# A Strassen-Winograd scheme for the down projection of a transformer layer

**Trace summary.** How to read it: one execution, slowest core, us unless ns; L and a number is a source line. 1 busy time by engine, 2 the same in 40 slices (tenths; PEclk the granted TensorE clock), 3 DMA queues, 4 the chain that set the end, 5 groups by cost and what they waited for, 6 DMA issues and landing times. The chain is left out here.

```text
span 2830.8 us, 36202 instructions
## 1 busy us (share of the span) xinstructions
PE 2612.5 (92%) x13660; PEld 1769.1 (62%) x13660; DVE 1271.2 (45%) x2546; ACT 677.0 (24%) x1258; POOL 653.7 (23%) x612
## 2 busy tenths in 40 slices
PE   8999996999788897688879997899999999999999
PEld 5555555899544443355556565567888888866665
DVE  4555554565256563244310103215777877730000
ACT  2433431233245565333310003111000000000000
POOL 0101111354134442433122001013233323300000
PEclk9999997999899999899989999999999999999999
DMA  5011105011521013877632103521111111132220
GB/s 215 25 49 49 42 32 186 23 37 53 167 62 50 19 47 99 311 252 248 233 139 79 75 0 119 156 88 38 45 45 30 45 45 45 30 67 69 72 72 16
DMA packets 214426, 246.15 MB, mean 87 GB/s; under 512 B 57521, under 2 KB 156338, under 8 KB 213874
## 3 DMA queue, kind: packets, MB, share of 16 engines
q1 hardware_dynamic: 194866, 176.80, 20.0%
q0 software_dynamic: 17744, 64.10, 6.4%
q10 hardware_dynamic: 1648, 3.01, 0.3%
HBM read 210.25 MB, written 37.81 MB: 88 GB/s over the span
## 5 line engine op out<-in xcount | busy, mean ns | idle before, releaser
L3333 PE MATMUL tr_bank<-ahead_turned,ahead_main 128*128 128x272 f32 x1056 | 249.2, 392 | 0.0
L3333 PEld LDWEIGHTS tr_bank<-ahead_turned,ahead_main 128*128 128x128 f32 x1056 | 200.6, 190 | 41.5
L1105 PE MATMUL front_wide<-front_w_nat,front_x 128*128 128x512 f32 (+1 forms) x576 | 224.2, 546 | 0.0
L3174 PE MATMUL tr_bank<-tr_early 128*128 128x364 f32 (+1 forms) x672 | 205.3, 468 | 1.6 <-issue 1.6
L3174 PEld LDWEIGHTS tr_bank<-tr_early 128*128 128x128 f32 x672 | 127.5, 190 | 78.8 <-issue 2.1
L1105 PEld LDWEIGHTS front_wide<-front_w_nat,front_x 128*128 128x128 f32 x576 | 109.4, 190 | 107.5 <-issue 95.7
L3374 PE MATMUL tr_bank<-tr_early,ahead_turned 128*128 128x364 f32 (+1 forms) x528 | 161.6, 468 | 1.7 <-issue 1.7
L3374 PE MATMUL tr_bank<-tr_early,ahead_main 128*128 128x364 f32 (+1 forms) x528 | 161.5, 468 | 0.0
L1091 PE MATMUL front_acc<-front_x,front_w_c 128*128 128x364 f32 (+1 forms) x480 | 150.1, 472 | 0.0
L1874 POOL TENSOR_SCALAR pa_s_win<-pa_s_win,pa_sums 128x640 f32<-128x640 f32 (+4 forms) x64 | 104.6, 1648 | 176.1 <-DVEq L1991 176.1
L3753 DVE TENSOR_TENSOR ahead_turned<-tr_bank,tr_res 128x728 f32<-128x728 f32 x8 | 7.3, 917 | 303.8 <-PE tr_bank L3374 303.8
(11 more groups left out here) (540 smaller groups left out, 4714.4 us busy)
## 6 DMA issues: line engine op xcount, KB each, us to landing
ahead_main<-in_cache_kv SPq DMA_DIRECT2D x136, 256.0 KB, 4.1
ahead_main<-in_w_up SPq DMA_DIRECT2D x44, 512.0 KB, 4.8
ahead_main<-in_cache_kv POOLq DMA_DIRECT2D x80, 256.0 KB, 4.6
ns_last<-in_cache_kv POOLq DMA_DIRECT2D x40, 256.0 KB, 4.7
ahead_main<-in_cache_memT POOLq DMA_DIRECT2D x2, 4096.0 KB
tr_early<-in_cache_memV POOLq DMA_DIRECT2D x2, 4096.0 KB
front_w_c<-in_w_chan SPq DMA_DIRECT2D x12, 512.0 KB, 3.3
front_w_nat<-in_w_nat POOLq DMA_DIRECT2D x3, 2048.0 KB, 17.7
```

The costliest lines, as they stand in the source:

```text
L1105: mm = pe.matmul(wide[:, s, 0:b - a], x[:, k, i * P:(i + 1) * P], w_nat[:, k, a:b], start=(k == 0), stop=(k == KD - 1))
L3174: mm = pe.matmul(acc[n % 2][:, g, 0:b - a], w[:, k, c * P:(c + 1) * P], src[:, k, a:b], start=(k == 0), stop=(k == KD - 1))
L3333: mm = pe.matmul(out[:, h, :], w[:, k, :], b[:, k, cols], start=(k == 0), stop=(k == KD // 2 - 1))
```

**Timings so far.**

| quantity | value |
|---|---|
| median of 3 runs | 2828.38 us (2828.21 to 2833.24) |
| the profiled execution: its span | 2830.8 us |
| TensorE busy | 2612.5 us, 92% of the span, 13660 matmul records |
| VectorE busy | 1271.2 us, 45% |
| ScalarE busy | 677.0 us, 24% |
| GpSimd busy | 653.7 us, 23% |
| DMA moved | 246.15 MB, mean 87 GB/s |
| last matmul record of the down projection begins | 2824.7 us |

**Computes.**

```python
def _conv_ffn(x, buf, norm_w, w_up, conv_w, conv_b, w_down):
    up = _rms(x, norm_w) @ w_up
    h, buf_new = _causal_dwconv(up, buf, conv_w)
    a, u = jnp.split(h + conv_b, 2, axis=-1)
    return (jax.nn.silu(a) * u) @ w_down, buf_new      # w_down: 2816 x 1024
...
    f, ffn_buf_new = _conv_ffn(h, ffn_buf, ...)
    return h + f, ...
```

**Patch.** The down projection is split in two along the 2816 inner rows, along the 1024 outputs and along the 1088 tokens, and computed as seven products of half-size blocks by Winograd's form. The products go in the order 1, 2, 5, 3, 7, 6, 4, each in four chunks of 128 output channels; a chunk is 2 groups of 272 tokens times 11 inner rows. The sums of blocks of `gT` are made in place by VectorE, between products. The sums of blocks of `w_down` are made by GpSimd, from weights loaded anew for each product: 40 loads of 128x1408 float32 (704 KB) through six slots, in place of 8 blocks of 22 tiles. ScalarE keeps product 1, VectorE adds the other products to kept partial sums and then the residual, and ScalarE's queue loads residuals and stores `yT` in 16 half-rows. The weights come in another layout, so that each partition's 1408 values of a load lie together in memory. The loops are unrolled.

```diff
-        w_dn = [flat[:, 0:FT * P].rearrange("p (f n) -> p f n", f=FT) for flat in (flat_h, w3[:, 4 * D:4 * D + FT * P])]
+        FH, QT = FT // 2, KD // 2
+        WT = FH * P
+        w_dn = [flat_h[:, WT * n:WT * (n + 1)] for n in range(6)]
+        d_one = [ahead.main[:, HALF * c:HALF * (c + 1)] for c in range(QT)]
+        d_two = [ahead.main[:, HALF * (QT + c):HALF * (QT + c + 1)] for c in range(QT)]
+        d_both = [ahead.main[:, HALF * (2 * QT + c):HALF * (2 * QT + c + 1)] for c in range(QT)]
+        d_sum = [ahead.main[:, 6528:6528 + WT], ahead.main[:, 6528 + WT:6528 + 2 * WT], res[:, :, :].rearrange("p a n -> p (a n)")[:, 0:WT], small[:, 0:WT]]
+        d_res = [small[:, 2176 + HALF * n:2176 + HALF * (n + 1)] for n in range(2)]
+        d_y = [rbc[:, HALF * n:HALF * (n + 1)] for n in range(2)]
+        D11, D12, D21, D22 = [gT[:, FH * r:FH * (r + 1), HALF * s:HALF * (s + 1)] for r in range(2) for s in range(2)]
+        D_ORDER = (1, 2, 5, 3, 7, 6, 4)
+        D_LOADS = {1: [(0, 0)], 2: [(0, 1)], 5: [(1, 0), (1, 1)], 3: [(0, 1), (0, 0)], 7: [(0, 0), (1, 0)], 6: [(0, 0)], 4: [(1, 1)]}
+        D_WEIGHTS = [(n, c, r, q) for n in D_ORDER for c in range(QT) for r, q in D_LOADS[n]]
+        D_OUT = [(2, c, 0, 0) for c in range(QT)] + [(6, c, k, 1) for c in range(QT) for k in range(2)] + [(4, c, 1, 0) for c in range(QT)]
+
+        def d_at(n, c):
+            return QT * D_ORDER.index(n) + c
+
+        def d_load(n, c, k):
+            return [w[:2] for w in D_WEIGHTS].index((n, c)) + k
...
+        def d_bank(at):
+            at = 2 * ((len(FILLED) + at) % 4)
+            return bank[:, at:at + 2, 0:HALF // 2]
...
+                def load_dn(at):
+                    n, c, r, q = D_WEIGHTS[at]
+                    if at >= 6:
+                        was = D_WEIGHTS[at - 6]
+                        sp.wait_ge(d_done, d_at(was[0], was[1]) + 1)
+                    sp.dma_start(w_dn[at % 6], io["w_down"][q, QT * r + c]).then_inc(dn_here[at % 6], 16)
...
                 sp.wait_ge(p_done[1], FT)
-                load_dn(0, 0, 0)
-                sp.wait_ge(p_done[6], FT)
-                load_dn(1, 1, 0)
-                load_dn(1, 1, 1)
+                load_dn(0)
                 sp.wait_ge(p_done[7], FT)
-                load_dn(0, 0, 1)
-                sp.wait_ge(p_done[4], FT)
-                load_dres(0, 0)
-                load_dres(1, 1)
+                load_dn(1)
+                load_dn(2)
+                sp.wait_ge(p_done[2], FT)
+                for at in range(3, len(D_WEIGHTS)):
+                    load_dn(at)
...
+                def weights(n, c, k):
+                    at = d_load(n, c, k)
+                    pool.wait_ge(dn_here[at % 6], 16 * (at // 6 + 1))
+                    return w_dn[at % 6]
+
+                pool.wait_ge(p_done[4], FT)
+                pool.wait_ge(value_conv, FT)
+                for c in range(QT):
+                    a21, a22 = weights(5, c, 0), weights(5, c, 1)
+                    pool.tensor_tensor(d_sum[c], a21, a22, ALU.add).then_inc(ds_ready, 1)
+                for c in range(QT):
+                    a12, a11 = weights(3, c, 0), weights(3, c, 1)
+                    pool.tensor_tensor(a12, a12, a11, ALU.add)
+                    pool.drain()
+                    pool.tensor_tensor(a12, a12, d_sum[c], ALU.subtract).then_inc(dw_ready, 1)
+                for c in range(QT):
+                    a11, a21 = weights(7, c, 0), weights(7, c, 1)
+                    pool.tensor_tensor(a11, a11, a21, ALU.subtract).then_inc(dw_ready, 1)
+                for c in range(QT):
+                    a11 = weights(6, c, 0)
+                    pool.tensor_tensor(a11, d_sum[c], a11, ALU.subtract).then_inc(dw_ready, 1)
...
-                def down_chunk(n, g, fs_):
-                    lo, hi = SPLIT[g]
-                    for fi in fs_:
-                        mm = pe.matmul(acc[n][:, g, 0:hi - lo], w_dn[n][:, fi, :], gT[:, fi, lo:hi], start=(fi == 0), stop=(fi == FT - 1))
-                    return mm
...
+                def down_product(n, c, b):
+                    at = d_at(n, c)
+                    if at < 4:
+                        pe.wait_ge(p_taken[FILLED[len(FILLED) + at - 4][1]], FT)
+                    elif at < 4 + QT:
+                        pe.wait_ge(d1_kept, at - 3)
+                    else:
+                        pe.wait_ge(d_taken, at - 7)
+                    w = d_load(n, c, 0)
+                    if n == 5:
+                        pe.wait_ge(ds_ready, c + 1)
+                        flat = d_sum[c]
+                    else:
+                        flat = w_dn[w % 6]
+                        if n in (3, 7, 6):
+                            pe.wait_ge(dw_ready, QT * (3, 7, 6).index(n) + c + 1)
+                        else:
+                            pe.wait_ge(dn_here[w % 6], 16 * (w // 6 + 1))
+                    out, w = d_bank(at), flat.rearrange("p (f n) -> p f n", f=FH)
+                    for h in range(2):
+                        cols = slice(h * HALF // 2, (h + 1) * HALF // 2)
+                        for f_ in range(FH):
+                            mm = pe.matmul(out[:, h, :], w[:, f_, :], b[:, f_, cols], start=(f_ == 0), stop=(f_ == FH - 1))
+                    mm.then_inc(d_done, 1)
...
+                pe.wait_ge(y_used, FH)
+                for c in range(QT):
+                    down_product(1, c, D11)
                 pe.wait_ge(y_used, FT)
-                for g in range(3):
-                    mm = down_chunk(0, g, range(FT - 1, FT))
-                mm.then_inc(dn_summed, 1)
-                pe.wait_ge(dn_here[1], 32)
-                for g in range(3):
-                    mm = down_chunk(1, g, range(FT))
-                mm.then_inc(dn_summed, 1)
-                with pe.Fori(1, KD // 2) as i:
-                    for n in range(2):
-                        pe.wait_ge(dn_here[n], 32 * (i + 1))
-                        pe.wait_ge(bank_read, 2 * i + n - 1)
-                        for g in range(3):
-                            mm = down_chunk(n, g, range(FT))
-                        mm.then_inc(dn_summed, 1)
+                for c in range(QT):
+                    down_product(2, c, D21)
+                pe.wait_ge(dt_ready, 1)
+                for c in range(QT):
+                    down_product(5, c, D11)
+                for c in range(QT):
+                    down_product(3, c, D22)
+                pe.wait_ge(dt_ready, 2)
+                for c in range(QT):
+                    down_product(7, c, D12)
+                pe.wait_ge(dt_ready, 3)
+                for c in range(QT):
+                    down_product(6, c, D22)
+                pe.wait_ge(dt_ready, 4)
+                for c in range(QT):
+                    down_product(4, c, D21)
...
+                act.wait_ge(evicted, FT)
+                for c in range(QT):
+                    act.wait_ge(d_done, c + 1)
+                    act.activation(two(d_one[c]), d_bank(c), ACT.Copy).then_inc(d1_kept, 1)
+                for k in range(len(D_OUT)):
+                    rows_, cols = rows_of(k)
+                    act.wait_ge(dn_ready, k + 1)
+                    act.dma_start(io["yT"][rows_, cols], d_y[k % 2]).then_inc(y_out[k % 2], 16)
+                    if k + 2 < len(D_OUT):
+                        load_dres(k + 2)
...
+                def product(n, c):
+                    dve.wait_ge(d_done, d_at(n, c) + 1)
+                    return d_bank(d_at(n, c))
+
+                def store_y(k, src):
+                    dve.wait_ge(dres_here[k % 2], 16 * (k // 2 + 1))
+                    dve.wait_ge(y_out[k % 2], 16 * (k // 2 + 1))
+                    dve.tensor_tensor(d_y[k % 2], src, d_res[k % 2], ALU.add).then_inc(dn_ready, 1)
+
+                dve.wait_ge(d_done, QT)
+                dve.tensor_tensor(D11, D12, D11, ALU.subtract).then_inc(dt_ready, 1)
+                dve.wait_ge(d1_kept, QT)
+                for c in range(QT):
+                    p2 = product(2, c)
+                    dve.tensor_tensor(two(d_two[c]), p2, two(d_one[c]), ALU.add).then_inc(d_taken, 1)
+                    dve.drain()
+                    store_y(c, d_two[c])
+                dve.wait_ge(y_used, FT)
+                dve.tensor_tensor(D12, D22, D12, ALU.subtract).then_inc(dt_ready, 1)
+                for c in range(QT):
+                    p5 = product(5, c)
+                    dve.tensor_tensor(two(d_both[c]), p5, two(d_one[c]), ALU.add).then_inc(d_taken, 1)
+                dve.drain()
+                for c in range(QT):
+                    p3 = product(3, c)
+                    dve.tensor_tensor(two(d_two[c]), p3, two(d_both[c]), ALU.add).then_inc(d_taken, 1)
+                dve.tensor_tensor(D22, D22, D11, ALU.subtract).then_inc(dt_ready, 1)
+                dve.drain()
+                dve.tensor_tensor(D21, D21, D22, ALU.subtract).then_inc(dt_ready, 1)
+                for c in range(QT):
+                    p7 = product(7, c)
```

(92 more changed lines are left out.)

**Outcome.** The kernel now needs 1.4% less time.

| quantity | before | after |
|---|---|---|
| median of 4 runs each, side by side | 2830.81 us (2828.21 to 2836.38) | 2790.18 us (2786.77 to 2793.16) |
| ratio, with its 95% interval | | 0.9855 [0.9838, 0.9871] |
| profiled execution: its span | 2830.8 us | 2791.2 us |
| down projection on TensorE, records and length | 1056, 322.04 us | 1232, 282.35 us |
| from its end to the end of the span | 5.6 us | 5.4 us |

A forecast was written before the change was run, and what follows sets the result against it. The prediction took TensorE to bound the kernel's end: 2828.4 us, less 39.6 for the shorter down projection, plus 2 of stalls, gives 2790.8 us, in a range of 2786 to 2804 us.

The forecast's parts named there:

- main term: Down projection on TensorE: 1232 records at the up projection's pace take 282.4 us if nothing stalls, 39.6 us less.
- The added sums: Beside TensorE: GpSimd's twenty weight sums and VectorE's four fit into a product's 40 us, narrowly while product 7 runs.
- The 2 us of stalls: Product 3, six slots: loads and sums take 19.6 to 22.8 us against 20.2 us ahead; about 2 us allowed in all.
- the loading: Product 3's weights: 704 KB takes 6.6 us, by 4.8 us for 512 KB; two in a row 13.2 us.
- The sums themselves: GpSimd's weight sums of 1408 columns: 3.2 us each, by 2.49 us for 1088; product 3's eight take 25.6 us.
- VectorE beside GpSimd: VectorE's sums of 5984 columns: some 19 us each where they meet GpSimd's, by 1.75 us for 544.
- The start and the tail: Both ends of the down projection: start no worse, since product 1 needs only the first eleven rows; tail about the same.
- The way to the other side: Products 5, 3, 7: loading and summing take some 30 us, giving back all 39 us; about 2830 us; slower 0.04.
- Long sums on VectorE: VectorE's four sums of 5984 columns between products: 8 us each, by 0.73 us for 544.

**Why the prediction was right.**

**The main cause.** TensorE works through the end of the kernel without a pause, so its time is its columns. The change takes away one block product in eight and keeps the pace: 322.04 us of down projection became 282.35, at 229.2 ns a record, the pace of the up projection before it. That was the main term (282.4 us forecast). That it is the columns and not the new form is shown by the same form with eight products in place of seven: its stretch took 322.68 us and the kernel 0.9998 [0.9987, 1.001] of the time before.

**The added sums.** The prediction held that twenty weight sums on GpSimd and four sums of gated rows on VectorE run beside TensorE. They do, wholly: with all of them cut to one column, the stretch on TensorE stayed at 282.35 us.

**The 2 us of stalls: a size that was off.** The prediction allowed 2 us at product 3, the fourth in the order, whose weights need two loads and two sums a chunk: it put 19.6 to 22.8 us on these, where six slots give them 20.2. There was no stall. The term that was mis-sized is the loading: the prediction scaled another load's 4.8 us for 512 KB up to 6.6 us for 704 KB and put two in a row, 13.2 us. The trace has 4.3 us for one (the median) and 6.1 us for the pair, since the second is issued 0.33 us behind the first and is under way while the first lands. The trace of the kernel before held nearer rows than the one that was scaled, its own loads of `w_down` (KB of each, median us from issue to landing):

```profile
ahead_turned<-in_w_down SPq DMA_DIRECT2D x4, 1088.0 KB, 6.0
ahead_main<-in_w_down SPq DMA_DIRECT2D x4, 1088.0 KB, 5.4
...
ahead_main<-in_w_down SPq DMA_DIRECT2D x4, 320.0 KB, 6.2
ahead_turned<-in_w_down SPq DMA_DIRECT2D x4, 320.0 KB, 6.5
```

The 1088 KB, more than 704, land in less than the 6.6 us of the prediction. In most blocks the 320 KB are issued next, at most 1.8 us behind them, and together they are the 1408 KB of the pair: the last of it lands 6.2 to 6.5 us after the second issue, so at most some 8 us after the first, and not 13.2. Whether the new layout also makes a load quicker was not tested. The sums themselves came as forecast, 3.16 us each. The chain took 12.6 us, with 7.6 to spare. That its place was rightly named is shown by taking slots away: with four slots for the weights in place of six, the longest waits of TensorE, 3.8 and 2.5 us, are there, and with two slots it waits 12.4 to 13.3 us before each of product 3's chunks.

**VectorE beside GpSimd: a wrong mechanism without effect.** The prediction read 1.75 us for a sum of 544 columns beside GpSimd, against 0.73 us alone, as a pace more than halved, and so gave a sum of 5984 columns some 19 us beside GpSimd. It takes 6.4 us alone and 9.2 at worst: the two engines take turns by whole instructions, as the next section but one shows. In product 7, where the prediction saw little room for them, VectorE's two sums took 6.4 and 9.2 us.

**The start and the tail.** The prediction held the start to be no worse, since the first product needs only the first half of the gated rows, and the tail about the same. Both were too cautious. The gap of 1.7 us between the two projections is gone, but for another reason than the rows: in the kernel before, the 21 rows that the first block asks for were done at 2488.9 us, and its last weights, issued at 2494.1 us, landed 3.2 us later. TensorE waited until VectorE had taken the last product of the up projection out of PSUM and scaled it. Below, in the kernel before, are VectorE's last instruction of that and TensorE's first matmuls behind it:

```profile
2502.27 0.72 DVE L3721 TENSOR_TENSOR tr_small<-ahead_main,tr_rbc 128x544 f32<-128x544 f32 x1
...
2503.13 3.30 PE L3374 MATMUL tr_bank<-tr_early,ahead_turned 128*128 128x364 f32 x10 [1.71 <-issue]
```

VectorE ends at 2502.99 us, and TensorE begins 0.14 us later. In the changed kernel a chunk waits, of PSUM, only for its own banks, and TensorE begins at 2503.3 us, before the same instruction of VectorE:

```profile
2504.34 0.73 DVE L3790 TENSOR_TENSOR tr_small<-ahead_main,tr_rbc 128x544 f32<-128x544 f32 x1
```

The tail went from 5.6 to 5.4 us. So two small errors, stalls that did not come and a gap that closed, point the same way; by the two profiled executions the gain in the changed part is 41.7 us and not 37.6. That the median still came out within 1 us of the forecast of 2790.8 us is luck: the runs beside it of the kernel before were themselves slower than the ones that the forecast started from, 2830.81 against 2828.38 us. The medians alone cannot tell the two gains apart, since the interval of their ratio reaches from 36 to 46 us.

**The way to the other side.** The prediction saw the gain given back if loads and sums took about 30 us; they take 12.6. With two slots, where TensorE waits for them bare, the kernel took 2954.2 us: hidden or bare, the same sums and loads decide between 41 us gained and 123 us lost against the kernel before.

**What to carry to other kernels.**

Where the matrix engine runs without a pause, a product left out is worth its columns at the pace in the trace, and what it costs in sums on other engines is nothing as long as each chain of load and sum is shorter than the work that lies ahead of its use. Work out that lead in buffers: here six slots gave 20.2 us for a chain of 12.6, four gave 10.1 and cost 12.7 us, two gave none and cost 168. Take the length of the chain from the landing of the loads as they overlap, not from one load's time multiplied.

**What the runs showed of the hardware.**

**A wait of TensorE can cost twice.** The mean granted clock of TensorE was 1.00 (2.4 GHz) throughout the changed kernel's down projection. With two slots for the weights, a chunk that came after a wait of 9 to 13 us had 0.77 to 0.87 in the mean and took 11.9 to 13.4 us in place of 10.1: it began at the lower level of 1.2 GHz (0.50) and ended at 1.00, as in the chunk that began at 2705.6 us, where the clock was 0.50 up to 2710.9 us and 1.00 from 2712.3 us on. Over the stretch that added 32.6 us to 135.6 us of waits. With four slots it added 4.6 us to 8.2, most of it behind the waits of 2.5 and 3.8 us, while behind those of 0.9 and 1.0 us the clock stayed at 1.00. Whoever prices these stalls by the waits alone is a fifth to a third too low. The Trainium skill, page "TensorE: Matmul & The Clock Gate", section "HAM oscillation — how this bites in real kernels", tells of a kernel whose matmuls start throttled after each wait for a transfer; the traces with two and with four slots agree where the waits are 2.5 us and longer.

**GpSimd and VectorE take turns by whole instructions.** Timeline of the changed kernel at the start of product 7, VectorE's two sums of 5984 columns and the GpSimd sum between them:

```profile
2665.50 6.38 DVE L3844 TENSOR_TENSOR tr_early<-tr_early 128x5984 f32<-128x5984 f32 x1
2670.78 4.12 POOL L3171 TENSOR_TENSOR ahead_turned<-ahead_turned 128x1408 f32<-128x1408 f32 x1 [6.89 <-DMA ahead_turned<-in_w_down]
2671.97 9.18 DVE L3846 TENSOR_TENSOR tr_early<-tr_early 128x5984 f32<-128x5984 f32 x1
2680.77 3.42 POOL L3171 TENSOR_TENSOR ahead_turned<-ahead_turned 128x1408 f32<-128x1408 f32 x1 [5.87 <-DMA ahead_turned<-in_w_down]
```

VectorE's first sum runs to 2671.88 at its usual 6.38 us. GpSimd's, begun at 2670.78, ends at 2674.90, which is 3.0 us after that: it waited, and then took about its usual 3.16 us. VectorE's second sum, begun at 2671.97, ends at 2681.15, 6.25 us after GpSimd's end: it waited in its turn for some 2.8 us. So a meeting costs at most the rest of one instruction of the other engine, and no running sum is slowed. The 1.75 us that the prediction took for a slower pace are such a wait too, as the kernel before shows:

```profile
2460.68 2.50 POOL L3146 TENSOR_TENSOR tr_early<-tr_early,tr_small 128x1088 f32<-128x1088 f32 x1 [16.97 <-DVEq L3740]
...
2462.01 1.75 DVE L3694 TENSOR_TENSOR tr_early<-tr_early 128x544 f32<-128x544 f32 x1
2463.13 1.75 POOL L3121 TENSOR_TENSOR ahead_main<-ahead_main 128x512 f32<-128x512 f32 x1
```

GpSimd's first sum ends at 2463.18 us, and VectorE's, begun beside it, ends 0.58 us later; GpSimd's next, begun beside VectorE's, ends 1.12 us behind that one. VectorE's additions out of PSUM, 0.71 to 0.73 us each, show no such wait. The Trainium skill, page "SBUF — State Buffer", section "Who interferes with whom", says that a VectorE instruction with two inputs in SBUF contends with a GpSimd instruction that reads SBUF, and calls the contention over their shared ports an exclusive lock. The trace agrees; that the lock lasts a whole instruction for these sums is read here from the trace.

**Long sums on VectorE are cheaper by the column.** 5984 columns took 6.38 us, where eleven times the 0.73 us for 544 columns, as the prediction had it, makes 8.0. The Trainium skill, page "VectorE: DVE Perf Modes", section "The TRN2 errata — SBUF-src ops pay a fixed extra latency per instruction", gives an fp32 addition of N columns (N + 151) / 0.96 ns, an estimate of 6.39 us here and of 0.72 us for 544 columns; the trace agrees with both.
